# Layer norm of a decoder trunk: order of the statistics, a root on ScalarE, and identity matmuls in TensorE's waits

### What is the reference?

```python
def layer_norm(x, g, b):
    xf = x.astype(F32)
    mu = jnp.mean(xf, axis=-1, keepdims=True)
    var = jnp.mean(jnp.square(xf - mu), axis=-1, keepdims=True)
    return ((xf - mu) * lax.rsqrt(var + LN_EPS) * g.astype(F32) + b.astype(F32)).astype(x.dtype)

def deepnorm_residual(x, h, g, b):
    return layer_norm(DEEPNORM_ALPHA * x + h, g, b)
...
    for i in range(DEPTH):
        ...
        xp = deepnorm_residual(xp, hp, ln_g[i, 0], ln_b[i, 0])
        xs = deepnorm_residual(xs, hs, ln_g[i, 0], ln_b[i, 0])
        xp = deepnorm_residual(xp, swiglu(xp, ffn_w_in[i], ffn_w_out[i]), ln_g[i, 1], ln_b[i, 1])
        xs = deepnorm_residual(xs, swiglu(xs, ffn_w_in[i], ffn_w_out[i]), ln_g[i, 1], ln_b[i, 1])
```

### What was edited?

The spread of the mean over the partitions stands first on TensorE, ahead of the reductions of both sums. VectorE centres four tiles as soon as the mean is there, before it forms the variance, and a fifth behind the reciprocal and a weight split. The power on GpSimd is replaced by a root on ScalarE and a reciprocal on VectorE. For tiles 1 to 7 ScalarE writes `x` first and makes `x_h` as a copy of it; before it applied gain and shift twice. In six of the eight norms TensorE multiplies the identity by itself in its three waits: 11 times ahead of the sums, 10 times ahead of the deviation, 13 times ahead of the first tile.

```diff
-NORM = dict(stat=3, ln_v=4, ln_rs=1, ln_b=1, ln_d=8, ln_e=8, x_n=8, x_hi=8, x_lo=8)
+NORM = dict(stat=3, ln_v=4, ln_sd=1, ln_rs=1, ln_b=1, ln_d=8, ln_e=8, x_n=8, x_hi=8, x_lo=8)
+EARLY = 4
@@ GpSimd
-            def deviation(stage):
-
-                at = marks.here(stage)
-                pool.wait_ge(*at("ln_v", 4))
-                G.tensor_tensor(lrs, lve, mhalf.to_broadcast([P, QT + 1]), ALU.pow).then_inc(S["ln_rs"], 1)
-
@@ ScalarE
             def norm(stage, which):
                 at = marks.here(stage)
+                act.wait_ge(*at("ln_v", 4))
+                C.activation(lve, lve, ACT.Sqrt).then_inc(S["ln_sd"], 1)
                 for c in range(DC):
                     act.wait_ge(*at("ln_e", c + 1))
                     col = which * DC + c
-                    C.activation(x_h[:, c, :], ln_e[:, c], ACT.Identity, scale=lncol[:, 0, col:col + 1],
-                                 bias=lncol[:, 1, col:col + 1]).then_inc(S["x_hi"], 1)
-                    C.activation(x[:, c, :], ln_e[:, c], ACT.Identity, scale=lncol[:, 0, col:col + 1],
-                                 bias=lncol[:, 1, col:col + 1]).then_inc(S["x_n"], 1)
+
+                    def affine(to):
+                        return C.activation(to[:, c, :], ln_e[:, c], ACT.Identity, scale=lncol[:, 0, col:col + 1],
+                                            bias=lncol[:, 1, col:col + 1])
+
+                    if c == 0:
+                        affine(x_h).then_inc(S["x_hi"], 1)
+                        affine(x).then_inc(S["x_n"], 1)
+                    else:
+                        affine(x).then_inc(S["x_n"], 1)
+                        x_hi(at, c, "x_n")
@@ VectorE
             def norm(stage):
                 at = marks.here(stage)
                 mean, square = (ps[:, 6 + n, STAT_AT:STAT_AT + QT + 1] for n in range(2))
+
+                def less_mean(c):
+
+                    V.tensor_tensor(halves(ln_e[:, c]), halves(x[:, c]), ps[:, 4:6, 0:HALF], ALU.subtract
+                                    ).then_inc(S["ln_d"], 1)
+
                 dve.wait_ge(*at("stat", 1))
+                dve.wait_ge(*at("sum_q", 0))
+                for c in range(EARLY):
+                    less_mean(c)
+                dve.wait_ge(*at("stat", 2))
                 V.tensor_copy(lve, mean).then_inc(S["ln_v"], 1)
                 dve.wait_ge(*at("ln_v", 1))
                 V.tensor_tensor(lve, lve, lve, ALU.mult).then_inc(S["ln_v"], 1)
-                dve.wait_ge(*at("stat", 2))
+                dve.wait_ge(*at("stat", 3))
                 dve.wait_ge(*at("ln_v", 2))
                 V.tensor_tensor(lve, square, lve, ALU.subtract).then_inc(S["ln_v"], 1)
                 dve.wait_ge(*at("ln_v", 3))
                 V.tensor_scalar(lve, lve, 0.0, EPS, ALU.max, ALU.add).then_inc(S["ln_v"], 1)
+                dve.wait_ge(*at("ln_sd", 1))
+                V.reciprocal(lrs, lve).then_inc(S["ln_rs"], 1)
                 if last_unit(stage):
                     split_next(split_lo, dve, *last_unit(stage))
...
-                dve.wait_ge(*at("stat", 3))
-                dve.wait_ge(*at("sum_q", 0))
-                less_mean(0)
-                less_mean(1)
+                less_mean(EARLY)
                 dve.wait_ge(*at("ln_b", 1))
                 for c in range(DC):
                     dve.wait_ge(*at("ln_d", c + 1))
                     V.tensor_tensor(halves(ln_e[:, c]), halves(ln_e[:, c]), ps[:, 6:8, 0:HALF], ALU.mult
                                     ).then_inc(S["ln_e"], 1)
-                    if c + 2 < DC:
-                        less_mean(c + 2)
+                    if c + EARLY + 1 < DC:
+                        less_mean(c + EARLY + 1)
                     if c:
                         x_lo(at, c - 1, True)
@@ TensorE
+            def hold(n):
+
+                for _ in range(n):
+                    M.matmul(ps[:, 0, 0:2 * P], ident_r[:], ident_r[:].unsqueeze(1).broadcast_to([P, 2, P]),
+                             start=True, stop=True)
+
             def norm(stage, before):
                 at = marks.here(stage)
+                held = stage not in ("norm0b", "norm3b")
+                pe.wait_ge(*at("z_add", -1))
+                if held:
+                    hold(11)
+                pe.wait_ge(*at("sum_s", 0))
+                for b, cols in enumerate(prompt_halves()):
+                    mm = M.matmul(ps[:, 4 + b, 0:HALF], avg[:], sum_s[:, cols], start=True, stop=True)
+                mm.then_inc(S["stat"], 1)
                 for n, (total, name) in enumerate(((sum_s, "sum_s"), (sum_q, "sum_q"))):
...
-                for b, cols in enumerate(prompt_halves()):
-                    mm = M.matmul(ps[:, 4 + b, 0:HALF], avg[:], sum_s[:, cols], start=True, stop=True)
-                mm.then_inc(S["stat"], 1)
+                if held:
+                    hold(10)
                 pe.wait_ge(*at("ln_rs", 1))
...
                 mm.then_inc(S["ln_b"], 1)
+                if held:
+                    hold(13)
```

More of the change, by code:

```diff
@@ L755, in _ @@
                 if kind_of(stage) == "norm":
-                    deviation(stage)
                     if stage == "norm0a" and "pool1" in there:
@@ L1762, in norm @@
                 V.tensor_scalar(lve, lve, 0.0, EPS, ALU.max, ALU.add).then_inc(S["ln_v"], 1)
+                dve.wait_ge(*at("ln_sd", 1))
+                V.reciprocal(lrs, lve).then_inc(S["ln_rs"], 1)
                 if last_unit(stage):
                     split_next(split_lo, dve, *last_unit(stage))
-                def less_mean(c):
-                    V.tensor_tensor(halves(ln_e[:, c]), halves(x[:, c]), ps[:, 4:6, 0:HALF], ALU.subtract
-                                    ).then_inc(S["ln_d"], 1)
-                dve.wait_ge(*at("stat", 3))
-                dve.wait_ge(*at("sum_q", 0))
-                less_mean(0)
-                less_mean(1)
+                less_mean(EARLY)
                 dve.wait_ge(*at("ln_b", 1))
```

### Where does the old version spend its time?

The page is one execution under the profiler, slowest core; times in us unless marked ns, Lnnn a source line. Parts: engine busy times, 40 slices in busy tenths (PEclk is TensorE's granted clock), DMA queues, the critical chain, the costliest instruction groups (busy, mean ns, idle before and its releaser), DMA issues.

```text
span 3310.9 us, 54894 instructions
## 1 busy us (share of the span) xinstructions
PE 3082.7 (93%) x23315; PEld 2901.3 (88%) x23315; DVE 1567.0 (47%) x2418; ACT 1016.1 (31%) x1428; POOL 223.9 (7%) x350
## 2 busy tenths in 40 slices
PE   8999997999976999988787899999999999799997
PEld 7898895999975999987677799999889989599996
DVE  4555555333357333358765453234555555533234
ACT  3333332322233222232333142222523333332223
POOL 0111111000000000010001100000021011100000
PEclk9999997999987999999888899999899999799998
DMA  6345333232311332321122323233244433333230
GB/s 146 131 132 159 128 115 124 81 111 71 103 50 54 92 99 83 102 65 44 52 58 71 121 71 103 82 89 96 87 149 125 148 131 115 109 89 108 76 101 35
DMA packets 491331, 323.11 MB, mean 98 GB/s; under 512 B 29179, under 2 KB 467707, under 8 KB 491130
## 3 DMA queue, kind: packets, MB, share of 16 engines
q1 hardware_dynamic: 464338, 230.14, 24.4%
q0 software_dynamic: 26800, 90.18, 8.0%
HBM read 275.90 MB, written 44.82 MB: 97 GB/s over the span
## 4 chain that ended last, share of the span: by engine, by line
PE 75%; issue 14%; DVE 8%; ACT 2%; POOL 0%; DMA 0%; another core or an unknown queue 0%; POOLq 0%; SPq 0%; ACTq 0%; DVEq 0%
PE ps L474 59%; PE ps L1813 2%; PE ps L524 2%; PE ps L1943 2%; PE ps L526 2%; PE ps L525 2%; PE ps L505 1%; PE ps L1933 1%; DVE wf L1533 1%; DVE tiny L1531 1%; DVE wf L1778 1%; PE ps L2276 1%; DVE x_l L1165 1%; PE ps L2288 1%; DVE w_l L451 1%
## 5 line engine op out<-in xcount | busy, mean ns | idle before, releaser
L474 PE MATMUL ps<-x_h,w_h 128*128 128x260 f32 x4576 | 941.6, 287 | 10.4 <-DVE w_l L451 8.2
L474 PE MATMUL ps<-x_h,w_l 128*128 128x260 f32 x4576 | 927.9, 285 | 0.0
L474 PE MATMUL ps<-x_l,w_h 128*128 128x260 f32 x4576 | 926.9, 284 | 0.0
L451 DVE TENSOR_TENSOR w_l<-w_raw,w_h 128x1024 fp32r<-128x1024 f32 (+3 forms) x440 | 528.1, 1200 | 793.9 <-ACT w_h L445 793.2
L474 PEld LDWEIGHTS ps<-x_h,w_h 128*128 128x128 f32 x4576 | 715.4, 191 | 34.2 <-issue 23.7
L445 ACT ACTIVATE w_h<-w_raw 128x1024 fp32r<-128x1024 f32 (+3 forms) x440 | 456.0, 1036 | 904.1 <-PE ps L474 874.3
L474 PEld LDWEIGHTS ps<-x_h,w_l 128*128 128x128 f32 x4576 | 711.6, 190 | 0.0
L474 PEld LDWEIGHTS ps<-x_l,w_h 128*128 128x128 f32 x4576 | 711.4, 190 | 0.0
L474 PE MATMUL ps<-rr,w_h 128*128 128x260 f32 x3968 | 639.3, 283 | 2.2 <-DVE w_l L451 1.1
L474 PEld LDWEIGHTS ps<-rr,w_h 128*128 128x128 f32 x3968 | 543.4, 188 | 4.1 <-issue 3.0
L474 PE MATMUL ps<-rr,w_l 128*128 128x260 f32 x1984 | 399.3, 283 | 0.0
(11 more groups left out here) (268 smaller groups left out, 2785.1 us busy)
## 6 DMA issues: line engine op xcount, KB each, us to landing
w_raw<-in_ffn_w_in SPq DMA_DIRECT2D x176, 512.0 KB, 3.9
w_raw<-in_ret_w_in SPq DMA_DIRECT2D x96, 512.0 KB, 4.0
out<-wf POOLq DMA_DIRECT2D x72, 512.0 KB, 3.3
wf<-in_state_ret POOLq DMA_DIRECT2D x64, 512.0 KB, 5.5
w_raw<-in_ffn_w_out SPq DMA_DIRECT2D x32, 768.0 KB, 4.9
w_raw<-in_ffn_w_out SPq DMA_DIRECT2D x32, 640.0 KB, 4.3
w_raw<-in_ret_w_out SPq DMA_DIRECT2D x64, 256.0 KB, 2.9
w_raw<-in_dsa_w_in SPq DMA_DIRECT2D x27, 512.0 KB, 3.9
```

The lines of the kernel that those rows point to most:

```text
L451: V.tensor_tensor(whole(stage, k, w_l[:, n % 2, 0:m]), landed(stage, k, n, m), whole(stage, k, w_h[:, n % 2, 0:m].bitcast(F32)), ALU.subtr ...
L474: mm = M.matmul(ps[:, 2 * (n % 2) + b, 0:HALF], lhs[:, c, :], rhs[:, c, cols], start=(c == 0 and term == 0), stop=(c == cs - 1 and term == 2))
```

### How fast was the old version?

| what | value |
| --- | --- |
| median of three runs | 3307.99 us (3306.15 to 3312.09) |
| profiled execution, time and span | 3312.6 us, 3310.9 us |
| busy: TensorE, VectorE, ScalarE, GpSimd | 3082.7 (93%), 1567.0 (47%), 1016.1 (31%), 223.9 (7%) us |
| chain that ended last | PE 75%, issue 14%, DVE 8%, ACT 2% |
| mean granted TensorE clock, whole execution | 0.951 |
| granted clock, 565.5 to 590 us (norm0a) | 0.72, TensorE busy 21.09 of 24.50 us |
| granted clock, 964 to 985 us (norm0b) | 0.55, TensorE busy 6.54 of 21.00 us |

### What was expected?

Nothing feeds TensorE in a norm, so each of the eight norms' whole length counts, as a serial chain. Six norms at 2.2 us and two at 1.4 sum to 16 us off 3308: 3292 us, range 3281 to 3302.

### Faster or slower?

The edit hardly moved the run time (-0.23%).

The changed kernel takes 3302.86 us (median, 3300.27 to 3307.59) against 3310.57 us before (3306.15 to 3315.17), 19 runs of each; the ratio is 0.9977, 95% interval 0.9970 to 0.9983. So it is faster by 7.7 us, about half of the 16 us forecast, and outside of the range given. The profiled execution took 3304.24 us, with a span of 3302.6 us.

The account below looks back on a forecast made before the run.

Parts of the forecast that it names:

- Root and reciprocal: In the norms, GpSimd's 1.99 us (1.2 to 2.1 elsewhere) becomes ScalarE and VectorE work on five columns, about 0.5 us together.
- The head: From first statistics matmul to end of the deviation's spread, 8.95 us in norm0a: 0.8 us saved in six held norms.
- the deviation's spread: TensorE's spread of the deviation, 2.73 us, should fall to about 1.5 where identity matmuls hold the clock.
- VectorE's split and fifth centring: Weight split and one more centring behind the reciprocal take 1.9 us, losing some 0.4 us of the spread's gain.
- Mean first, centrings under the statistics: Mean's spread ahead of the statistics adds 2.08 us, perhaps 1.7 with clock kept up; four centrings fit under the statistics.
- The tail: Tile work up to the last low part: ScalarE sets the pace, about 1.45 us a tile; 13.4 for 14.86, 1.4 saved.
- The table loads: Root and Silu need different tables; new 1.28 us loads stand before the wait, beside busy TensorE, so count as hidden.
- The way to 3318 us: Sqrt loads in up loops and norms: some twenty lying bare give 3308 - 16 + 26; slower by over 0.2%: 0.04.

### Why the prediction missed: the direction held, the size did not

**What made it faster.** The gain shows in VectorE's tail: with five tiles centred ahead, its way from the first multiplication to the last low part fell from 14.82 to about 13.54 us in every one of the eight norms, 10.3 us in all, and 2.0 us of that went into a longer wait behind it. The main cause that this is left as a gain is the root with its reciprocal, the largest single part by the runs. The new order lengthens the way to the deviation by about what root and reciprocal save there; with the power back on GpSimd and all else kept, the kernel took 3315.6 us, 4.4 us more than before and 12 more than the changed kernel. Second come the identity matmuls: without them the kernel took 3309.8 us, only 1.3 us less than before; with them it is 7.7 us less. In norm0a the granted clock from 574.5 to 580 us is 1.00 with them and 0.50 without; without them the Silu behind the first weight unit comes 2.06 us behind the last low part, with them 1.31. They bring 4.1 us in the norms of the two traces; the other 2.7 us between these two executions lie mostly in the attention and retention stages, where no identity matmul stands. The new order comes third: without the ten identity matmuls ahead of the spread, the kernel took 3302.0 us with it and 3306.0 with the old order. The three do not add up, since each leans on the others; the new order with neither root nor identity matmuls was not tried.

**Root and reciprocal: right.** They were taken as about 0.5 us in place of 1.2 to 2.1. From the end of the variance (570.59) to the end of the reciprocal (571.06) norm0a took 0.47 us, and with the power back the deviation came 1.3 us later on average, 10.5 us over eight norms.

**The head: wrong, and the largest miss.** The prediction saved 0.8 us in each of six heads, 4.8 us; measured, the eight heads grew from 64.4 to 66.9 us, so 7.3 us are missing. The step that failed is the deviation's spread: it was to fall from 2.73 to 1.5 us in six norms because the identity matmuls hold the clock, and these were given no time of their own. It fell to 1.50 in norm2b alone; elsewhere it took 2.15 to 2.73, and the eight spreads together fell by 2.7 us (21.8 to 19.1), where 7.4 were counted. In norm0a the granted clock was 0.56 there in spite of the identity matmuls, and at half speed the ten of them last 2.48 us and hold the spread up: it starts 0.9 to 1.3 us behind the deviation in four norms. So the way from the ready deviation to the first multiplication grew by 1.7 us over eight norms, where some 5 were to be saved (7.4 less 0.4 in each of six norms for VectorE's split and fifth centring): 6.7 of the 7.3 us. Without the ten this way was 2.7 us shorter and the heads 1.8. The prediction's own terms also give 0.6 us a norm (1.5 and 1.2 saved, 1.7 and 0.4 lost), and not 0.8.

**Mean first, centrings under the statistics: wrong, but near in sum by luck.** By the prediction's terms the mean's spread costs 1.7 us and root and reciprocal give 1.5 back, so the deviation comes 0.2 us later; it came 0.1 us later on average (41.8 to 42.6 us over eight norms). Two errors cancel. The mean's spread took 1.1 to 1.2 us where the clock was up. And the four centrings do not "fit under the statistics" in five of the norms: in norm0b the statistics end 3.24 us behind the start, but VectorE centres until 3.7 and forms the variance only then, and the reciprocal ends at 4.87; with three centrings ahead it ended at 4.27. The prediction had read norm0a, where the statistics run at half clock for 3.6 us; in norm0b, at a higher clock, they took 2.39 before. With three ahead in place of four (both without the ten) the deviation was ready 2.8 us sooner over eight norms, and the kernel took 3300.1 us against 3302.0. With the old order (statistics first, no centring ahead, root kept) it was ready 12.8 us sooner: what the root saved, the new order spent.

**The tail: right in VectorE, wrong in what comes of it.** 1.4 us a norm was forecast and 1.3 measured at the last low part. But it was taken as the end of the norm. In the four a-norms and norm1b the next stage waits for TensorE, which in norm0a from the fourth tile on ran without a pause and ended later behind the last low part than before (1.31 us against 0.60), since ScalarE now writes `x` first and copies the high part from it, which brings the high parts of the second to fourth tile about 0.7 us later. With ScalarE's old order put back the Silu again followed by 0.60 us. In norm0b and norm3b, which wait for `x` itself, the whole way was 1.9 us shorter. Tail and what follows it gave 8.3 us (118.6 + 4.3 before, 108.3 + 6.3 after) where 11.2 were forecast.

**The table loads: right.** ScalarE has 31 loads of 1.28 us against 8. In norm0a they are issued straight behind the activation before and ahead of the wait: one runs from 566.36 under the statistics, one from 587.36 under the product. The four stretches with the feed-forward products take the same 373.4 to 373.6 us with and without the new loads. The row on which this rested was weaker than it was read: the load at 1944.20 us of the kernel before ends at 1945.48 and its Silu starts at 1945.58, with no wait between; but that Silu follows the last low part by the same 0.60 us as in norm0a, where no load stood. The way to 3318 us did not come about. The Trainium skill, "ScalarE: Activation LUTs", section "What ACT_TABLE_LOAD costs", has the load at about 1283 ns, as the trace does, and a drain of about 1380 ns with it, 2.66 us for a switch. Here, with ScalarE's old order, the last activation of norm0a ends at 589.26 and the Silu starts at 590.66, with the load between: 1.40 us for the switch, so by this trace the drain does not come on top.

**The sum.** Heads +2.5, tails and what follows -8.3, in all -5.7 us in the norms (rounded), against -16 forecast. In the two profiled executions 2.6 us more lie outside of them, and the change edits nothing there: 1.8 us in the attention stage, 1.1 in the retention stage behind norm2b, where TensorE's first 3.6 us ran at a granted clock of 1.00 against 0.54 before. These stages also moved between kernels that differ in the norms alone (attention from 457.3 to 461.9 us), so it is not shown that this part comes from the change.

### What carries over to other kernels?

Work moved into an engine's gap fits only if the gap is measured at the clock at which it will run: read it in every instance of the stage, the shortest above all, and put what the critical chain needs ahead of it in the engine's program. Filler matmuls paid here where TensorE's next tiles limited the stage; placed ahead of a wait that ends soon they must be shorter than that wait at half clock, or they become the wait. When one engine's part of a pipeline is shortened, compute what its neighbour can do with tiles that come sooner before the gain is booked.

### What did the runs show of the hardware?

The same TensorE program got different clocks in norms of one execution. Norm1b and norm2b of the changed kernel start alike (statistics 2.29 us in both), yet the spread takes 2.73 us in the first and 1.50 in the second; timeline, norm1b first:

```profile
1437.89 2.29 PE L2298 MATMUL ps<-avg,wf 128*128 128x1 f32 x20
1440.04 1.77 PE L2281 MATMUL ps<-ident_r 128*128 128x256 f32 x10
1441.86 2.73 PE L2309 MATMUL ps<-ident,tiny 128*128 128x128 f32 x12
```

```profile
2317.20 2.29 PE L2298 MATMUL ps<-avg,wf 128*128 128x1 f32 x20
...
2319.35 1.44 PE L2281 MATMUL ps<-ident_r 128*128 128x256 f32 x10
...
2321.17 1.50 PE L2309 MATMUL ps<-ident,tiny 128*128 128x128 f32 x12 [0.38 <-DVE tiny L1778]
```

Norm1a's head took 10.85 us in the changed kernel's profiled execution and 8.15 us with ScalarE's old order, which alters nothing in a head. The Trainium skill, "TensorE: Matmul & The Clock Gate", section "Part 1: The HAM clock gate (the "warmup" mystery)", says that the number of slow matmuls varies from run to run of one kernel; these two kernels, alike in the head, fit that. So one profiled execution is a weak witness for a difference of a few us: the timed runs of the kernel before lay up to 9.6 us apart.

In norm0a of the changed kernel TensorE was busy 4.49 of 4.50 us from 565.5 to 570 us, with the mean's spread and twenty matmuls of one column, and all of the time to 574.5; yet the granted clock was 0.68 in the first stretch and 0.56 in the second, so it was at its lower level for most of both.
